# Routing with replaced top values, a third fixed expert, biases moved, and modulation blocks weighed one step sooner

### What is the reference?

```python
mod = (silu(c) @ w_ada + b_ada)                  # shift, scale, gate of mixer and experts
h = modulate(rms_norm(x, norm_mix_g), sh_m, sc_m)
x = x + g_m * hybrid_mixer(h, w_in, conv_w, w_s, b_s, ln_v_g, w_out)
h = modulate(rms_norm(x, norm_ffn_g), sh_f, sc_f)
logits = h @ router_w + router_b                 # 256 x 32
top_logit, top_e = lax.top_k(logits, 4)
top_w = jax.nn.softmax(top_logit, axis=-1)
# for each expert e and its tokens: 1024 -> 2048 -> 1024
gu = xs @ w_gu[e] + b_gu[e]
gate, up = min(gu[:, :1024], 7), clip(gu[:, 1024:], -7, 7)
y = (gate * sigmoid(1.702 * gate) * (up + 1)) @ w_dn[e] + b_dn[e]
x = x + g_f * sum(top_w * y)
out = rms_norm(x, final_norm_g)
```

### What was edited?

- The blocks of `w_ada` are weighed one section sooner in four of eight cases; the first sum comes one section sooner, the second one later.
- The logits are summed for each tile of 128 tokens in a bank of its own, with the parts of the first four slices and of the shift added through `stack`; the part for the shift now goes with them.
- The mask of the four largest is made by `match_replace` on the logits with the four largest and a comparison, in place of `max_index` and one-hot rows. Weights are the exponentials times the mask.
- `FIXED` is 3, and the six loads of expert 2 wait for `first_ready` only.
- The rows of `x` are put into the output banks around the ranks; the bias of the down product is added before the last two experts, the bias of the first product after the first unit of each stream. Two stretches of idle transposes are left out.

```diff
-    WEIGH_AT = {1: (1, 0), 4: (1, 1), 7: (1, 2), 10: (1, 3), 13: (2, 0), 16: (2, 1), 18: (2, 2), 20: (2, 3)}
-    SUM_AT = {12: 1, 22: 2}
+    WEIGH_AT = {1: (1, 0), 4: (1, 1), 7: (1, 2), 9: (1, 3), 12: (2, 0), 15: (2, 1), 17: (2, 2), 20: (2, 3)}
+    SUM_AT = {11: 1, 23: 2}
...
-        b_dn = EW[:, 0:HALF]
-        part = EW[:, 2 * HALF:2 * HALF + T]
+        b_raw, b_dn = EW[:, 0:HALF], mod[:, 2, :]
+        part = EW[:, 2 * HALF:2 * HALF + T + P]
+        sq_junk = EW[:, HALF:2 * HALF]
...
-        FIXED = 2
+        FIXED = 3
...
+        lg = [B[a][:, 0:E] for a in range(TA)]
+        lg_shift = B[0][:, E:2 * E]
...
-            sp.wait_ge(x_added, 1)
+            sp.wait_ge(spread_out, NQ)
             load(11, 1)
...
+            sp.wait_ge(first_ready, 1)
+            before = sp.value_load(freed_first, min_val=0, max_val=UNITS * ALL_ROUNDS)
+            for j in range(UNITS):
+                sp.wait_ge(released, before + (j + 1))
+                load(j, FIXED - 1)
             sp.wait_ge(order_ready, 2)
             with sp.Fori(0, TURNS - 1) as i:
-                for r in range(TURN):
-                    next_expert(TURN * i + r, UNITS * r)
-            next_expert(E - 2 - TURN, 0)
+                for q in range(1, TURN + 1):
+                    next_expert(TURN * i + q, UNITS * (q % TURN))
             before, e = next_expert(E - 1 - TURN, UNITS, last=True)
...
-            thirds = rank_at[:, FIXED:E].rearrange("p (g t) -> p t g", t=3)
             few = (E - FIXED) // 3
+            thirds = rank_at[:, FIXED:FIXED + 3 * few].rearrange("p (g t) -> p t g", t=3)
+            over_thirds = rank_at[:, FIXED + 3 * few:E]
             MILD = 2
             for to, n, step, base in ((thirds[:, 0, 0:MILD], MILD, 1, FIXED + few - MILD), (thirds[:, 0, MILD:few], few - MILD, 1, FIXED),
-                                      (thirds[:, 1, :], few, -1, E - 1), (thirds[:, 2, :], few, 1, FIXED + few)):
+                                      (thirds[:, 1, :], few, -1, E - 1), (over_thirds, E - FIXED - 3 * few, 1, FIXED + 2 * few), (thirds[:, 2, :], few, 1, FIXED + few)):
...
+            act.wait_ge(part_done, 1)
+            A(part, B[6][:, 0:T + P], ACT.Copy).then_inc(part_ready, 1)
             act.wait_ge(x2_var, 1)
-            A(stat[:, STD2:STD2 + TA], stat[:, VAR2:VAR2 + TA], ACT.Sqrt).then_inc(x2_std, 1)
-            act.wait_ge(h2T_done, 4)
-            A(hT[:, QW:KT, P:T], B[3][:, :].rearrange("p (k t) -> p k t", t=P), ACT.Copy).then_inc(h2T_act, 1)
-            act.wait_ge(part_done, 1)
-            A(part, B[6][:, 0:T], ACT.Copy).then_inc(part_ready, 1)
-            act.wait_ge(top_ready, 1)
+            act.wait_ge(c_eps, 1)
+            A(stat[:, STD2:STD2 + TA], stat[:, VAR2:VAR2 + TA], ACT.Sqrt, scale=1.0 / D,
+              bias=stat[:, EPS_AT:EPS_AT + 1]).then_inc(x2_std, 1)
+            turned(1, 1)
             for a in range(TA):
-                A(topw[:, a, :], top[:, a, 0:TOP_K], ACT.Exp, bias=negm[:, a:a + 1],
-                  accum_out=esum[:, a:a + 1]).then_inc(exp_done, 1)
+                act.wait_ge(top_ready, a + 1)
+                A(negm[:, a:a + 1], top[:, a, 0:1], ACT.Copy, scale=-1.0).then_inc(negm_ready, 1)
+                act.wait_ge(negm_ready, a + 1)
+                A(expd[:, a, :], logits[:, a, 0:E], ACT.Exp, bias=negm[:, a:a + 1]).then_inc(exp_done, 1)
+            act.wait_ge(wts_ready, 1)
+            for a in range(TA):
+                A(wts4[:, a, :].rearrange("p (r e) -> p r e", e=E), chosen[:, a, :].unsqueeze(1).broadcast_to([P, P // E, E]),
+                  ACT.Copy, scale=esum[:, a:a + 1]).then_inc(w4_ready, 1)
...
+            def choose(a):
+
+                dve.wait_ge(lg_done, a + 1)
+                if a == 0:
+                    step(V.tensor_tensor(shl, lg_shift, rb, ALU.add))
+                step(V.scalar_tensor_tensor(logits[:, a, 0:E], lg[a], stat[:, RST2 + a:RST2 + a + 1], shl, ALU.mult, ALU.add))
+                V.max(top[:, a, :], logits[:, a, 0:E]).then_inc(top_ready, 1)
+                dve.wait_ge(top_ready, a + 1)
+                step(V.memset(top[:, a, TOP_K:8], ABSENT))
+                step(V.match_replace(zap[:, a, :], top[:, a, :], logits[:, a, :], TAKEN))
+                V.tensor_tensor(mask[:, a, :], zap[:, a, 0:E], logits[:, a, 0:E], ALU.not_equal).then_inc(mask_ready, 1)
+
+            def keep_chosen(a):
+
+                dve.wait_ge(exp_done, a + 1)
+                dve.wait_ge(mask_ready, a + 1)
+                step(V.scalar_tensor_tensor(chosen[:, a, :], expd[:, a, :], 1.0, mask[:, a, :], ALU.mult, ALU.mult, accum_out=esum[:, a:a + 1]))
+
             h_norm(0, 0)
+            dve.wait_ge(absent_set, 1)
+            choose(0)
+            choose(1)
             h_norm(0, 1)
             h_norm(1, 0)
-            dve.wait_ge(shl_done, 1)
-            V.tensor_tensor(shl, B[0][:, 0:E], rb, ALU.add).then_inc(shl_ready, 1)
-
-            dve.wait_ge(shl_ready, 1)
-            dve.wait_ge(lg_done, 1)
-            for a in range(TA):
-                step(V.scalar_tensor_tensor(logits[:, a, :], B[6][:, T + a * E:T + (a + 1) * E], stat[:, RST2 + a:RST2 + a + 1],
-                                            shl, ALU.mult, ALU.add))
-            for a in range(TA):
-                step(V.max(top[:, a, :], logits[:, a, :]))
-            V.tensor_scalar(negm, top[:, :, 0], -1.0, None, ALU.mult).then_inc(top_ready, 1)
-            for a in range(TA):
-                step(V.max_index(topi[:, a, :], top[:, a, :], logits[:, a, :]))
-            step(V.tensor_copy(topf, topi))
-            oh = onehot.rearrange("p (a j) e -> p a j e", a=TA)
-            for a in range(TA):
-                step(V.tensor_tensor(oh[:, a], iota[:, 0:E].unsqueeze(1).broadcast_to([P, TOP_K, E]),
-                                     topf[:, a, 0:TOP_K].unsqueeze(2).broadcast_to([P, TOP_K, E]), ALU.is_equal))
-            for a in range(TA):
-                V.tensor_reduce(mask[:, a, :], oh[:, a].rearrange("p j e -> p e j"), AX.X, ALU.max).then_inc(mask_ready, 1)
-            h_norm(1, 1)
-            dve.wait_ge(exp_done, TA)
             dve.wait_ge(mask_ready, TA)
-            step(V.reciprocal(esum, esum))
-            step(V.tensor_tensor(topw, topw, esum.unsqueeze(2).broadcast_to([P, TA, TOP_K]), ALU.mult))
-            for a in range(TA):
-                step(V.tensor_tensor(oh[:, a], oh[:, a], topw[:, a, :].unsqueeze(2).broadcast_to([P, TOP_K, E]), ALU.mult))
-
             dve.wait_ge(rank_done, 1)
...
             select(0)
+            h_norm(1, 1)
             for a in range(TA):
-                V.tensor_reduce(wts[:, a, :], oh[:, a].rearrange("p j e -> p e j"), AX.X, ALU.add).then_inc(wts_ready, 1)
-            dve.wait_ge(wts_ready, TA)
-            V.tensor_copy(wts4.rearrange("p a (r e) -> p a r e", e=E), wts[:, :, :].unsqueeze(2).broadcast_to([P, TA, P // E, E])).then_inc(wts_ready, 1)
-
+                keep_chosen(a)
+            V.reciprocal(esum, esum).then_inc(wts_ready, 1)
+            dve.wait_ge(wts_ready, 1)
             step(V.scalar_tensor_tensor(over, ranks[:, TA * E:TA * E + E].unsqueeze(2).broadcast_to([P, E, MAXR - 1]), 1.0 / CAP,
                                         iota[:, 1:MAXR].unsqueeze(1).broadcast_to([P, E, MAXR - 1]), ALU.mult, ALU.is_gt))
             step(V.tensor_reduce(nover, over, AX.X, ALU.add))
             V.tensor_scalar(n_rounds[:, 0:FIXED], nover[0:1, 0:FIXED], 1.0, None, ALU.add).then_inc(table_ready, 1)
+            V.tensor_scalar(freed_first, nover[0:1, 0:1], float(UNITS), None, ALU.mult).then_inc(first_ready, 1)
+            dve.wait_ge(hTg_done, 1)
+            V.tensor_copy(hTg, G[:, 0:QC].rearrange("p (q s) -> p q s", q=KQ)).then_inc(hTg_ready, 1)
+            select_bias(0)
+            V.tensor_tensor(wts[:, :, :], chosen, esum.unsqueeze(2).broadcast_to([P, TA, E]), ALU.mult).then_inc(wts_ready, 1)
+            dve.wait_ge(wts_ready, 2)
...
             select_weighted(0)
-            select_bias(0)
             dve.wait_ge(sw_ready, TA)
             V.tensor_scalar(pos[:, :, 0:1], pos[:, :, 0:1], -float(CAP), None, ALU.add).then_inc(pos_moved, 1)
-            dve.wait_ge(hTg_done, 1)
-            V.tensor_copy(hTg, G[:, 0:QC].rearrange("p (q s) -> p q s", q=KQ)).then_inc(hTg_ready, 1)
...
+            def route_early():
+
+                for k in range(4):
+                    M(B[6][32 * k:32 * k + 32, 0:T], rw[:, k, :], hT[:, k, :], start=True, stop=True)
+                for k in range(KT):
+                    j = k % 4
+                    t = M(B[6][32 * j:32 * j + 32, T:T + P], rw[:, k, :], shm[:, k:k + 1].broadcast_to([P, P]), start=(k < 4), stop=(k >= 4))
+                t.then_inc(part_done, 1)
+
+            def route(a, ks):
 
                 for k in ks:
-                    j = k % 4
-                    t = M(B[6][32 * j:32 * j + 32, 0:T], rw[:, k, :], hT[:, k, :], start=(k < 4), stop=(k >= 4))
```

(213 more changed lines are left out.)

1 line of the change is left out of this document (removed).

### What did one profiled run look like?

One profiled execution on the slowest core, in us unless ns is written; L12 is line 12 of the kernel. 1 busy time (PEld: TensorE's weight loads), 2 busy tenths in 40 slices (PEclk: granted clock), 3 DMA queues, 4 the chain that ended last, 5 costly groups with the idle time before them and its releaser, 6 DMA issues.

```text
span 1146.4 us, 24547 instructions
## 1 busy us (share of the span) xinstructions
PE 966.4 (84%) x10075; PEld 545.1 (48%) x10076; DVE 355.5 (31%) x803; ACT 244.3 (21%) x365; POOL 8.0 (1%) x28
## 2 busy tenths in 40 slices
PE   7999998998997976988889898898876876876775
PEld 6799997753443432444444444444332432332332
DVE  3688888661221211222122121221211211211112
ACT  3634433530111110111011111111100100110112
POOL 0010000000000000000000000000000000000000
PEclk9999999999999998999999999999898998999998
DMA  9999788999999999999999999999999999999996
GB/s 358 397 353 354 274 310 305 431 390 430 426 429 428 429 425 429 428 430 426 428 426 430 426 431 426 429 429 427 428 426 429 429 428 425 429 428 429 425 426 281
DMA packets 56013, 466.78 MB, mean 407 GB/s; under 512 B 5172, under 2 KB 6260, under 8 KB 27316
## 3 DMA queue, kind: packets, MB, share of 16 engines
q1 hardware_dynamic: 55728, 466.12, 98.1%
q10 hardware_dynamic: 260, 0.30, 0.1%
HBM read 465.35 MB, written 1.05 MB: 407 GB/s over the span
## 4 chain that ended last, share of the span: by engine, by line
PE 49%; DMA 37%; issue 5%; DVE 4%; SPq 3%; ACT 1%; PEld 0%; another core or an unknown queue 0%; PEldq 0%; POOL 0%; POOLq 0%; ACTq 0%; DVEq 0%
PE B L1439 26%; DMA trio<-in_w_down_dram 18%; DMA W<-in_w_down_dram 14%; PE B L1126 9%; DMA W<-in_w_gate_up_dram 4%; PE B L1461 3%; PE B L1450 3%; SPq L439 2%; PE B L1385 2%; DMA raw<-in_w_ada_dram 2%; PE B L1202 1%; PE B L1391 1%; SPq L443 1%; DVE spare L827 1%; DVE spare L826 1%
## 5 line engine op out<-in xcount | busy, mean ns | idle before, releaser
L1439 PE MATMUL B<-W,trio 128*32 128x512 f32 (+1 forms) x4784 | 459.3, 527 | 60.4 <-DMA W<-in_w_gate_up_dram 43.6
L1439 PEld LDWEIGHTS B<-W,trio 128*32 128x32 f32 x4784 | 182.7, 112 | 291.7 <-issue 153.5
L694 ACT ACTIVATE EW<-EW 128x256 f32<-128x256 f32 x46 | 19.2, 416 | 677.9 <-DVE EW L1058 677.9
L1058 DVE TENSOR_SCALAR EW<-B 128x256 f32<-128x256 f32 x46 | 19.5, 424 | 448.7 <-PE B L1439 448.7
L1450 PE MATMUL B<-b_gu,trio 128*32 128x256 f32 x736 | 56.4, 416 | 66.7 <-issue 55.2
L1126 PE MATMUL B<-hh,wh 128*128 128x256 f32 x384 | 109.5, 285 | 0.0
L1126 PE MATMUL B<-hl,wh 128*128 128x256 f32 x384 | 108.9, 284 | 0.0
L1126 PE MATMUL B<-hh,wl 128*128 128x256 f32 x384 | 108.9, 284 | 0.0
L1126 PEld LDWEIGHTS B<-hh,wh 128*128 128x128 f32 x384 | 74.1, 193 | 2.5 <-issue 2.5
L1461 PE MATMUL B<-EW,trio 32*128 32x256 f32 x752 | 67.2, 426 | 8.7 <-PE B L1461 7.8
L587 ACT ACTIVATE wh<-raw 128x2048 fp32r<-128x2048 f32 (+1 forms) x32 | 54.1, 1703 | 94.6 <-PE B L1126 76.9
(11 more groups left out here) (250 smaller groups left out, 705.0 us busy)
## 6 DMA issues: line engine op xcount, KB each, us to landing
W<-in_w_gate_up_dram SPq DMA_DIRECT2D x112, 2048.0 KB, 32.4
W<-in_w_down_dram SPq DMA_DIRECT2D x48, 2048.0 KB, 37.4
spare<-in_w_gate_up_dram SPq DMA_DIRECT2D x16, 2048.0 KB, 36.2
trio<-in_w_down_dram SPq DMA_DIRECT2D x15, 2048.0 KB, 40.5
raw<-in_w_in_dram SPq DMA_DIRECT2D x10, 2048.0 KB, 13.4
raw<-in_w_ada_dram SPq DMA_DIRECT2D x8, 2048.0 KB, 9.5
raw<-in_w_in_dram SPq DMA_DIRECT2D x4, 1024.0 KB, 15.8
W<-in_w_ada_dram SPq DMA_DIRECT2D x2, 2048.0 KB, 21.6
```

What stands on the lines that cost most here:

```text
L694: A(sg, gs, ACT.Sigmoid, scale=ALPHA).then_inc(sig_ready, 1)
L1058: V.tensor_scalar(halves(gs), paired(GU[:, 0:QC]), LIMIT, None, ALU.min).then_inc(gmin_ready, 1)
L1439: t = M(o, src[:, k % KQ, CAP * (k // KQ):CAP * (k // KQ) + CAP], w, start=(first and k == 0), stop=(k == KT - 1))
```

### How long did it take before?

| what | value |
|---|---|
| time, median of three | 1151.72 us |
| the profiled execution's own time | 1148.13 us |
| its span | 1146.4 us |
| TensorE busy | 966.4 us, 84% |
| VectorE busy | 355.5 us, 31% |
| ScalarE busy | 244.3 us, 21% |
| moved by DMA | 466.78 MB, mean 407 GB/s |
| chain that ended last | PE 49%, DMA 37%, issue 5%, DVE 4%, SyncE's queue 3% |
| mean granted TensorE clock | 0.964 |

### What did the forecast say?

The prediction took the kernel to be bound by its transfers, at about 428 GB/s. Its terms, 2.0 + 2.3 = 4.3 us, took 1151.7 us to 1147.4 us, range 1144.3 to 1150.6 us.

### What happened to the run time?

The edit cost 0.73% of the run time.

The changed kernel takes 1159.56 us (median of four, 1159.05 to 1160.21), against 1151.81 us of the kernel before; the ratio is 1.0073 with a 95% interval of 1.0055 to 1.0090. It is slower by 7.8 us. The profiled execution's own time is 1159.05 us, its span 1157.2 us, 10.8 us over the span before. The spans lie further apart than the medians because the profiled execution of the kernel before was 3.7 us under its median and that of the changed kernel 0.5 us; what follows accounts for the two spans.

A forecast was written before the change was run, and what follows sets the result against it.

The forecast's parts named there:

- only idle time of the transfers counts: From the last mixer sections on, time is won only where the load stream stands idle; TensorE or VectorE work alone wins nothing.
- the end would stay as it was: The experts after the two idle places and the end of the kernel were to stay unchanged.
- Weighing the blocks one step sooner brings the last block in sooner: Turn between the products, 185 to 195 us: second expert load about 2.3 us sooner; with the later sum, 2.0 us won.
- The sum one section later fills TensorE's wait: Before the sum at the turn between the products: the later sum fills TensorE's 4.8 us wait for VectorE.
- The first refill comes before the queue is empty: After the last early load, 245.2 to 252.5 us: a sooner first refill removes the whole 2.3 us of lost stream.
- the two terms: 2.0 us at the turn between the products plus 2.3 us at the first refill, summed to 4.3 us.
- A third fixed expert that starves the stream: Several rounds hold its buffers, starving the stream some 5 us more than is won: 1156 us; chance of slower 0.08.

### Why was the prediction wrong?

**The main cause.** The changed kernel is slower by 0.73% because two weighings, moved one section sooner, changed the order in which places for loads come free, while SyncE kept issuing the loads in its old order. A block of modulation weights, whose place was free at 160.9 us, waited in the list behind a block of output weights whose place was freed only at 163.2 us, 5.2 us later than before the change. Both went out together, the modulation block landed 13.6 us after its issue, and VectorE stood 10.6 us for it with the splits that TensorE needed behind it. One of those splits frees the place of the second output block, which went out at 184.4 us in place of 168.9 us, and the wait came again, 7.5 us long. From 175 to 185 us the transfers moved 9 GB/s, where they had moved 294 GB/s. With nothing changed but the order of the list, modulation blocks first, the changed kernel took 1145.84 us, 0.48% under the kernel before; with the new schedule alone in the kernel before, it took 1158.53 us, 0.80% over it. With only those two weighings put back where they were, the changed kernel took 1146.59 us, 0.40% under it; whether one of the two would do was not tried.

**What bounds the kernel.** The prediction said that only idle time of the transfers counts. That held: the rates of 160 to 255 us, compared window by window, give 10.3 of the 10.8 us between the two profiled spans (the medians differ by 7.8 us; the profiled execution of the kernel before was 3.7 us under its median), and the rate is 427 to 428 GB/s in every stretch of 100 us between 300 and 1100 us in both kernels. That the end would stay as it was held too: behind 1100 us the rates fall short of 428 GB/s by the equal of 10.0 us in both.

**"Weighing the blocks one step sooner brings the last block in sooner", worth 2.0 us.** This is the step that failed. It took a block to come in sooner when its own place is freed sooner, and left out that SyncE waits for the places in the order of its list, and that the block ahead in the list now had its place freed later. The wait could be read in the source: the list has the output block before the modulation block, and the split that frees the output block's place comes after the weighing once that is moved. In place of 2.3 us sooner, the second expert load went out 13.1 us later, at 203.8 us against 190.7 us. For the modulation block the old order cost two things: it went out 2.7 us after its place was free, and it took 13.6 us to land, where with the list reordered it went out at once and took 7.4 us. The 6.2 us behind the output block were thus the larger part. The mechanism itself was sound where the queue allowed it: with the list reordered the last weighing ended at 189.0 us, 1.7 us sooner than before the change, and the rates of 160 to 245 us give 1.7 us of stream for the 2.0 us forecast.

**The sum one section later fills TensorE's wait.** With the list reordered, and also with the last two weighings put back, the wait of 4.8 us before the sum is gone; in the changed kernel itself 3.7 us of it remained, since VectorE came there late.

**The first refill comes before the queue is empty, worth 2.3 us.** With the schedule of weighing and summing put back the refill went out at 244.2 us against 248.5 us, and the transfers ran at 427 GB/s from 245 to 255 us against 331 GB/s, which is 2.2 us of stream. That kernel took 1147.19 us, 0.24% (0.10 to 0.38%) under the kernel before, which is 2.8 us. The refill went out 0.9 us ahead of the order table and 4.1 us behind the count that it needs with a third fixed expert, so it no longer waited for either; what the third fixed expert and the shorter routing chain each won is not shown. But the two terms could not simply be added: with the stretch up to 200 us late, the early loads land late too, and the kernel with the new schedule and the old routing was hardly dry from 245 to 255 us (424 GB/s). In the changed kernel the routing thus had little left to win.

**A third fixed expert that starves the stream, 1156 us.** This was named as the strongest way to a slower kernel, and it is not what happened: with the third fixed expert and the old schedule the kernel was faster than before, and no stretch of 100 us between 200 and 1100 us was under 427 GB/s. The slower side was given a chance of 0.08, for another reason than the one that came, and the range ended 9 us under the time.

### What carries over to other kernels?

When work that frees buffers is moved, write down for each load on an in-order queue the latest of its own wait and of all waits ahead of it, before and after. A load whose place comes free sooner gained nothing here while one whose place was freed later stood ahead of it; the list has to be reordered with the work. Do the same for the consumer: a wait for that load, moved ahead of other work on its engine, makes all that work wait. Gains in a transfer-bound kernel are counted as gaps filled in the stream, and a gap behind a delay may already be closed by the delay.

### What did the runs show of the hardware?

Two loads of 2 MB issued 0.4 us apart on one queue were moved one behind the other and not side by side with equal ends: the first landed 9.1 us after its issue, at 172.3 us, the second 13.6 us after its own, at 177.2 us, and the 4.9 us between them are what 2.1 MB take at 428 GB/s. The same load landed 7.4 us after its issue when the other followed it by 2.3 us. The Trainium skill, "DMA: Bandwidth & Descriptors", section "Queues, rings and completion order", states that on each DMA engine the descriptors of a queue are consumed in ring order; by that rule the load issued second gets the tail, and the trace agrees for these two loads.

A stall of TensorE cost that engine more than its length. The granted clock was 1.00 from 120 us until it idled 6.3 us in the changed kernel; the matmuls behind the wait started 0.21 us apart, against 0.12 us ahead of it, and the granted clock was 0.58 from 180 to 185 us and 0.74 from 185 to 190 us. From 184.4 to 186.0 us, where the slow matmuls are, it was 0.50, the lower of the two levels, 1.2 in place of 2.4 GHz. After the kernel before had idled 4.8 us, 195 to 200 us was granted 0.76; where the reordered list left no such wait, it was 1.00 in every window of 10 us from 120 to 250 us, and from 250 to 255 us.

```profile
177.87 0.28 PE L1146 MATMUL B<-hl,wh 128*128 128x256 f32 x1
177.99 0.28 PE L1146 MATMUL B<-hh,wl 128*128 128x256 f32 x1
184.53 0.55 PE L1146 MATMUL B<-hh,wh 128*128 128x256 f32 x1 [6.26 <-DVE wl L797]
184.88 0.42 PE L1146 MATMUL B<-hl,wh 128*128 128x256 f32 x1
185.09 0.42 PE L1146 MATMUL B<-hh,wl 128*128 128x256 f32 x1
```
